# Conditioning weights in pieces under the first feed-forward, input-projection weights under its last down products, blocks of 5, 6 and 6 tiles

## What was changed

- Stage conditioning is gone as a stage. The first feed-forward begins with slices 0 and 1 alone (sh1, sc1), in the buffer of H. The other seven slices (order gt1, gt2, gt3, sh2, sc2, sh3, sc3) are 28 pieces of 256 columns, each loaded behind the weights of one group (groups 2 to 7 and 11 to 32, counted through the blocks) and multiplied behind that group's products; DVE adds the bias.
- The gate rows go through four transposes per half (behind groups 8, 9, 14, 15, 18, 19), a copy by DVE, a store to memory and loads that repeat a row over the partitions; the selection matrix and its products are gone, also at the head of the core stage.
- Tiles are taken in the order 16, 0, 1, ...; SP loads c before x, five tiles of x before the two slices are in, and the other twelve after them. Blocks are 5, 6 and 6 tiles; the sixth tile of block 1 is transposed and modulated behind block 0.
- w_in is no longer loaded in the mixing stage. POOL loads two of its nine parts behind the last group's weights, a third when the gate and up products are done, and the other six one by one between the post norms of the last block. The weights, x and the core stage's buffers share one tensor, AR, for this.

```diff
+COND_J = (2, 5, 8, 3, 4, 6, 7)
+COND_AT = list(range(2, 8)) + list(range(11, 33))
+GATE_AT = (8, 14, 18)
...
+    def piece_pool(V, i):
+        if i >= 2:
+            pool.wait_ge(s["c_mps"], 16 + 2 * (i - 1))
+        cg = piece_cols(i)[1]
+        pool.dma_start(out=V["WC"][i % 2][:, :, :], in_=wc_v[:, :, cg * 128:(cg + 2) * 128]).then_inc(s[wcs[i % 2]], 16)
...
+    def piece_pe(V, i):
+        pe.wait_ge(s["c_modt"], 7 + i)
+        pe.wait_ge(s[wcs[i % 2]], 16 * (i // 2 + 2))
+        for c in range(2):
+            for kc in range(8):
+                x = pe.matmul(V["pps"][:, c, :], lhsT=V["WC"][i % 2][:, kc, c * 128:(c + 1) * 128], rhs=V["scT"][:, kc, :],
+                              start=(kc == 0), stop=(kc == 7))
+            x.then_inc(s["c_mps"], 1)
...
+    PROJ_AT = (("g1",), ("g2",), ("g3",), ("a2",), ("a3",), ("a4",))
...
-            blocks = [list(range(0, 6)), list(range(6, 12)), list(range(12, 17))]
+            blocks = [list(range(0, 5)), list(range(5, 11)), list(range(11, 17))]
...
+                        at = 11 * bi + gi
+                        if gi == 0 and bi:
+                            pe.wait_ge(s["y_sb"], 2 * (q0 + tiles[0]))
+                        if at in COND_AT:
+                            piece_pe(V, COND_AT.index(at))
+                        for kg in range(3):
+                            if at - GATE_AT[kg] in (0, 1):
+                                gate_pe(V, kg, at - GATE_AT[kg])
...
+                    if bi == 0:
+                        transposes(blocks[1][5])
...
+                cond_pool(V)
                 for i in range(33):
...
+                    if i in COND_AT:
+                        piece_pool(V, COND_AT.index(i))
...
+                        if bi == 2:
+                            for r in range(4):
+                                pool.wait_ge(s["st%d" % r], 32)
+                            pool.wait_ge(s["gr_st"], 96)
+                            load_proj("a0")
+                            load_proj("a1")
+                            pool.wait_ge(s["gu_b"], u0 + 132)
+                            pool.wait_ge(s["c_mps"], 16 + 2 * len(COND_AT))
+                            load_proj("g0")
                         for t in blocks[bi]:
                             post_pool(P, t, q0 + t, T[t % 2], mv[t % 2])
+                            if bi == 2:
+                                for name in PROJ_AT[t - blocks[bi][0]]:
+                                    load_proj(name)
...
             def core_pe():
-                pe.wait_ge(s["c_ld"], 48)
-                gate_pe(1, G, GROW, SELc)
-                pe.wait_ge(s["gb_sb"], 8)
-                gate_pe(2, G, GROW, SELc)
-                pe.wait_ge(s["gb_sb"], 12)
                 u = Uses()
```

More of the change, by code:

```diff
@@ new lines, in _emit, with piece_cols, cond_pool @@
+    wc_v = A["w_cond"].rearrange("(kc p) n -> p kc n", p=128)
+    wcs = ("c_wc0", "c_wc1")
+    def piece_cols(i):
+        j, q = COND_J[i // 4], i % 4
+        return j, 8 * j + 2 * q
+    def cond_pool(V):
+        for j in range(2):
+            pool.dma_start(out=V["WC0"][j], in_=wc_v[:, :, j * D:(j + 1) * D]).then_inc(s[wcs[j]], 16)
+    def piece_pool(V, i):
[3 more added lines that the diff above has]
+        pool.dma_start(out=V["WC"][i % 2][:, :, :], in_=wc_v[:, :, cg * 128:(cg + 2) * 128]).then_inc(s[wcs[i % 2]], 16)
@@ L309, in gate_act @@
[L309 to L315 removed]
+        pool.tensor_tensor(out=P["XT"](t), in0=T[:], in1=P["LNB"][:], op=ALU.add).then_inc(s["x_new"], 1)
@@ new lines, in gate_pe, with gate_dve @@
+    def gate_pe(V, k, half):
+        jg = (2, 5, 8)[k]
+        pe.wait_ge(s["c_modt"], 8 + 4 * k + 3)
+        pe.wait_ge(s["gr_sb"], 2 * k + half)
+        for q in range(4):
+            i = pe.transpose(V["pY"][1][0:5, q * 128:(q + 1) * 128], MODT[:, jg * 8 + half * 4 + q, :], identf[:])
+        i.then_inc(s["gr_ps"], 1)
+    def gate_dve(V, k, half):
+        if k or half:
+            dve.wait_ge(s["gr_st"], 16 * (2 * k + half))
+        dve.wait_ge(s["gr_ps"], 2 * k + half + 1)
+        dve.tensor_copy(out=V["GROW"], in_=V["pY"][1][0:5, :]).then_inc(s["gr_sb"], 1)
@@ new lines, in gate_store, with gate_load @@
+    def gate_store(V, k):
+        for half in range(2):
+            sp.wait_ge(s["gr_sb"], 2 * k + half + 1)
+            if k or half:
+                sp.wait_ge(s["gr_st"], 16 * (2 * k + half))
+            sp.dma_start(out=GRS[:, k, half * 512:(half + 1) * 512], in_=V["GROW"]).then_inc(s["gr_st"], 16)
+    def gate_load(dst, k, sample, sem):
+        if not sample:
+            sp.dma_start(out=dst, in_=GRS[0:1, k, :].partition_broadcast(128)).then_inc(s[sem], 16)
+            return
+        for b in range(4):
+            sp.dma_start(out=dst[32 * b:32 * b + 32, :], in_=GRS[1 + b:2 + b, k, :].partition_broadcast(32)).then_inc(s[sem], 16)
@@ L355, in ffn_stage @@
             n0 = 34 * f
-            first = [0, 6, 12, 17]
+            first = [0, 5, 11, 17]
             def subs_of(bi):
```

289 lines of the change are left out of this document (136 added, 153 removed).

## The computation

```
mod = silu(c) @ w_cond + b_cond              # w_cond 1024 x 9216
sh1, sc1, gt1, sh2, sc2, gt2, sh3, sc3, gt3 = split(mod, 9)
x = post_norm(x, swiglu(x*(1+sc1)+sh1, f1_gate, f1_up, f1_down), 1+gt1, 0.5)
h = x*(1+sc2)+sh2
z = h @ w_in                                 # 1024 x 4168: retention, attention and indexer columns
x = post_norm(x, concat(retention(z), sparse_attention(z)) @ w_out, 1+gt2, 1.0)
x = post_norm(x, swiglu(x*(1+sc3)+sh3, f2_gate, f2_up, f2_down), 1+gt3, 0.5)
```

## Where the time went without the edit

| | us |
|---|---|
| three runs | 2702.10, 2826.29, 2875.61; median 2826.29 |
| the profiled execution, its own time | 2695.76 |
| its span on the slowest core (core 7) | 2694.3 |
| first product of the feed-forward | 193.2 |
| end of the gate and up products of blocks 0, 1, 2 | 345.2, 526.6, 700.9 |
| end of the last down product | 748.4 |
| first projection tile's transposes after the stage change (second tile) | 811.5 |
| end of the mixing stage | 1216 |

### One profiled run, no edit

The page is one execution under the profiler, slowest core; times in us unless marked ns, Lnnn a source line. Parts: engine busy times, 40 slices in busy tenths (PEclk is TensorE's granted clock), DMA queues, the critical chain, the costliest instruction groups (busy, mean ns, idle before and its releaser), DMA issues.

```text
span 2694.3 us, 47138 instructions; the slowest of 8 cores (2673.3 to 2694.3 us)
## 1 busy us (share of the span) xinstructions
PE 1896.7 (70%) x15427; PEld 1183.1 (44%) x15427; DVE 1100.0 (41%) x2356; ACT 1194.4 (44%) x2616; POOL 753.8 (28%) x738
## 2 busy tenths in 40 slices
PE   0155999999916887984256553786888878787775
PEld 0133555545403443542123332564665655555664
DVE  0001132242312543550435452666665655666432
ACT  0031132141112453542767684676676767675110
POOL 0001132151232665653023321131312121312411
PEclk9998999999957998995666766899998988889897
DMA  8969736718276877719067736625344352525354
GB/s 198 163 102 132 95 63 91 97 48 110 48 140 106 118 124 120 116 63 135 5 70 78 89 62 155 191 88 185 118 138 157 105 178 86 173 87 196 118 179 164
DMA packets 307936, 315.90 MB, mean 117 GB/s; under 512 B 144923, under 2 KB 238957, under 8 KB 307698
## 3 DMA queue, kind: packets, MB, share of 16 engines
q0 software_dynamic: 227376, 106.20, 33.0%
q1 hardware_dynamic: 80322, 206.68, 23.6%
HBM read 369.53 MB, written 61.02 MB: 160 GB/s over the span
## 4 chain that ended last, share of the span: by engine, by line
PE 44%; DMA 17%; issue 14%; ACT 9%; DVE 8%; POOL 6%; SPq 1%; DVEq 0%; ACTq 0%; POOLq 0%
PE p_G L2024 7%; PE p_pY L414 6%; PE p_pA L396 6%; PE p_G L2043 5%; PE p_pB L400 5%; PE p_Gr L622 5%; DMA s_WGU<-fgs_scratch 4%; DMA s_WC<-w_cond 3%; DMA s_WU<-f1u 3%; PE p_G L1821 2%; DMA y<-s_XF 2%; DVE s_M L1356 2%; DMA s_X<-xin 2%; PE p_IA L1234 2%; ACT s_M L1384 2%
## 5 line engine op out<-in xcount | busy, mean ns | idle before, releaser
L2024 PE MATMUL p_G<-s_xmT,s_WGU 128*128 128x256 bf16 (+1 forms) x3168 | 402.5, 289 | 158.9 <-DMA s_WGU<-fgs_scratch 87.4
L2024 PEld LDWEIGHTS p_G<-s_xmT,s_WGU 128*128 128x128 bf16 x3168 | 312.4, 106 | 231.8 <-issue 182.3
L1356 DVE TENSOR_SCALAR_CACHE_REDUCE s_M<-s_I,s_BS 128x1056 bf16<-128x1056 f32 (+14 forms) x270 | 236.1, 874 | 194.2 <-ACT s_BS L1391 168.3
L1384 ACT ACTIVATE s_M<-s_I,s_BS 128x1024 bf16<-128x1024 f32 (+13 forms) x270 | 222.2, 823 | 33.0 <-POOL s_I L1401 18.7
L396 PE MATMUL p_pA<-s_xmT,s_WG 128*128 128x512 bf16 (+2 forms) x1056 | 191.7, 326 | 48.4 <-DMA s_WU<-f1u 35.8
L464 DVE TENSOR_TENSOR s_H<-s_S,p_pB 128x512 bf16<-128x512 f32 (+2 forms) x132 | 70.0, 531 | 335.0 <-PE p_pB L400 333.0
L445 ACT ACTIVATE s_S<-p_pA 128x512 f32<-128x512 f32 (+2 forms) x132 | 62.3, 473 | 306.4 <-PE p_pA L396 306.2
L1279 ACT ACTIVATE s_R<-p_W 128x1024 bf16<-128x1024 f32 (+4 forms) x180 | 158.3, 887 | 72.1 <-PE p_W L1249 46.9
L2043 PE MATMUL p_G<-s_SR,s_HB 128*128 128x256 bf16 x1496 | 179.7, 281 | 11.8 <-DVE s_Tr L2096 9.9
L2067 ACT ACTIVATE s_S<-p_G 128x256 f32<-128x256 f32 (+1 forms) x198 | 72.3, 366 | 257.9 <-PE p_G L2024 257.1
L400 PE MATMUL p_pB<-s_xmT,s_WU 128*128 128x512 bf16 (+2 forms) x1056 | 185.0, 318 | 0.0
(11 more groups left out here) (219 smaller groups left out, 3247.8 us busy)
## 6 DMA issues: line engine op xcount, KB each, us to landing
s_WGU<-fgs_scratch SPq DMA_DIRECT2D x198, 512.0 KB, 4.5
s_WC<-w_cond POOLq DMA_DIRECT2D x9, 2048.0 KB, 23.2
s_WG<-f1g POOLq DMA_DIRECT2D x33, 512.0 KB, 5.9
s_WU<-f1u POOLq DMA_DIRECT2D x33, 512.0 KB, 7.9
s_X<-xin SPq DMA_DIRECT2D x17, 512.0 KB, 13.3
xs_scratch<-s_X SPq DMA_DIRECT2D x17, 512.0 KB, 2.6
s_Xm<-xs_scratch SPq DMA_DIRECT2D x17, 512.0 KB, 4.4
s_XR<-xs_scratch SPq DMA_DIRECT2D x17, 512.0 KB, 4.7
```

The costliest lines, as they stand in the source:

```text
L1356: dve.tensor_scalar(out=M[:, 0:n1], in0=x[:, 0:n1], scalar1=BS[:, 3:4], scalar2=0.5 * (nk - n1) - TOPK + 0.5, op0=ALU.is_gt, op1=ALU.add, ...
L1384: act.activation(out=M[:, n1:nk], in_=x[:, n1:nk], func=AF.Sign, scale=-1.0, bias=BS[:, 3:4], accum_out=BS[:, 5:6]).then_inc(s["sg"], 1)
L2024: i = pe.matmul(G[u.g % 2][:, 256 * part:256 * part + nt].rearrange("p (l n) -> p l n", n=128), lhsT=WGU[:, slot, part, kc, :], rhs=xmT[:, ...
```

## Forecast, written ahead of the run

PE waits for uncovered transfers from 0 to 193 and 748 to 850 us; the feed-forward is PE-bound except block 0. 149 us by the first projection row's end plus 4 in the core stage: 2695.8 - 153 = 2543 us, range 2515 to 2575.

## Timing with the edit

The kernel now needs 5.2% less time.

The changed kernel takes **2570.6 us** (median of 4 runs, 2568.8 to 2572.7); the ratio to the kernel before (2702.1 and 2718.8 us beside it) is **0.948** (95% interval 0.943 to 0.954). Measured again later, the same kernel takes 2569.1 to 2579.9 us (0.951, 0.947 to 0.955). All times, ratios and profiles here leave out runs in which one die was slowed, as the profiled 2695.8 us does and the earlier median of 2826.3 us does not, though in four of the experiments the cores 4 to 7 still ran a few us behind the others by the end of block 2. Against that profiled execution 125 us are gone, where 153 were forecast.

The account below looks back on a forecast made before the run.

Parts of the forecast that it names:

- Start: Opening of the kernel: two slices and seven tiles take 39.5 us, and the first gate product comes at 64 us instead of 193.
- Block 0: First feed-forward block: its gate products end at 216 us (345 before), with group 4 starting at 144.3.
- some 40: Sign that the forecast is right: one long wait of PE, some 40 us, ahead of group 4.
- At the queue's 10.7: Groups 5 to 8 of the first block come every 10.7 us: 7.1 for a group's loads, 3.6 for a piece.
- some 15 us: Time the store and loads of gt1 have, from group 9 to the first post norm.
- Block 0 to 1: Way between the first two blocks: five down tiles take 51.9 us, and the second block begins at 279 us.
- block 1: Second block: 116.1 us plus pieces and gate halves make 124.9, ending at 404, with the pieces covered by a hair.
- Block 2: Third block: starts at 469 us, gate and up products end at 590.5, six down tiles end at 647.5.
- Rival (a): The queue does not overlap the pieces, so each costs 5.3 us, in all three blocks; 2584 us, chance 0.17.
- rival (b): PE's clock falls at every group, 28 slow starts of 1.55 us cost 43; 2586 us, chance 0.06.
- Entry and first row: Mixing's start: second tile after 20 us, at 684; first row of projections takes 17, ending at 701 instead of 850.1.
- Core stage: Indexer keys: gates gone from PE and ACT, gate-row loads new on the queue; gain 4 us, between 0 and 8.

## Review

### Why the prediction was right, and where its sum was off

The forecast's case is the one that happened, 28 us short of its size. By the table's leads the misses, from one place to the next, are: start 5.8, block 0 4.0, blocks 1 and 2 with their down products 2.1, entry to mixing 6.8, first row a gain of 0.6, core stage 1.8; 20 in all. The slowest core's 8, which is chance, make it 28.

*Start: mis-sized.* 39.5 us were forecast for two slices and seven tiles; the second slice's products started at 45.2. The rate was read from a stretch in which 17 tiles moved beside two slices; now slices are most of it, and at a DMA share of 0.97 the first 46 us moved 183 GB/s, not 221. The 2.05 us for a tile held: two norm vectors out of the way gave 4.2.

*Block 0: right in kind.* The wait ahead of group 4, at 38.4, is the "some 40". Its two pieces cost 3.3 us each (3.6 forecast); with the start 4.5 late it came 6.4 late. "At the queue's 10.7" behind it was the wrong bound: PE works there at 9.8 us a group (slowest core) with 6 us of waits, and the unloaded pieces gave 1.1 us each, not 3.6. That the sum still came out near is luck. The late x tiles cost nothing there, as assumed. The "some 15 us" for gt1 hold with nothing left: DVE waits 8.4 us for the rows, and one group later PE waits too.

*Block 0 to 1, block 1:* 61.9 us pass between the blocks where 63 were forecast; block 1 takes 124.7 us on the slowest core where 124.9 were, and the pieces are covered. *Block 2* has the same work and came out at 122.4 (mean) for 121.2: the piece products take 0.55 us, not 0.46.

*Rival (a)* is out (3 us of 31), *rival (b)* too for the changed kernel: apart from a block's first products, no eight products of 512 columns took 3 us or more in blocks 1 and 2, and the clock is 0.99 there. The Trainium skill (TensorE: Matmul & The Clock Gate, HAM oscillation) describes a kernel that waits for a transfer in every tile and starts each at half clock. That shows in block 0: the eight products behind the waits of 5.28 and 38.4 us took 3.57 us, those behind 0.82 and 1.24 took 1.89. With the down weights spread over four groups such starts were worth some 7 us. The Trainium skill (DMA: Bandwidth & Descriptors, Anatomy of one DMA) gives a transfer a fixed cost of about 2.0 us beside its bytes. That does not add up here: 28 pieces taken away from cover cost 4.3 us each with two in flight, 0.7 more than the 3.6 put for their bytes.

*Entry and first row.* The two tiles and the row gained 26.6 and 22.1 us on the first tile, where 26.8 and 21.6 were forecast for them. What failed is the price taken for the first tile itself: it waits 27.4 us, 7 more than before, behind the last parts of w_in. The forecast put "the last part" into its 20 us for the way to the second tile and left the first tile's wait as it was; two other runs (20.0 and 20.1 us without those parts in the way) put it at 7. In length, from the last down product to the second tile, the entry is 38.5 us where 36.5 were forecast; the other 4.8 of the 6.8 come from working the gain out on the slowest core of before, whose entry was 63.1 us where the mean's was 58.3.

*Core stage: the step that failed in kind.* The gates on PE and ACT were worth nothing at the keys, and the six gate-row loads, named as "new on the queue" and given no price, delayed the keys by 6 us: at the first indexer product the lead is 6.8 less than at mixing's last tile (130.6), not 4 more. At the stage's first store 2 of these are back; at the end all 7 and 2 more in the first profile, 6 of the 7 in the second. That gain is luck as far as the runs show: from that store to the end the kernel before takes 1208.6 us, the changed kernel's two profiles 1201.5 and 1204.7, and the seven other profiles with the same core stage 1206.7 to 1216.0. Keys that came earlier were not seen to bring an earlier end.

### What to carry to other kernels

Work that is held by transfers can go under work that is held by TensorE, and the gain is then the idle stretch itself. Price it by the pace of the fuller of the two, and look at both: here a group takes 11.1 us with six tiles, while its loads land every 11.3. What a transfer costs depends on what stands behind it: the late x tiles cost nothing, the gate rows 6 us ahead of the keys, and one group's delay of the first gate rows 9.5. When a load is moved earlier, ask when its *last* part lands and which load waits behind that.

### What the runs showed that was not expected

- A long wait need not be worth its length: with the down weights spread over four groups PE's longest wait in block 0 fell from 36 us to some 10, all its waits together by 8, and the block's end moved by 2, since behind each of the four new waits PE ran at half clock for a while.
- POOL itself can stand in an issue with nothing in the profile to wait for: 12.1 us at the first piece behind the down weights, 20.7 us at the keys (10.55 before). A full queue would do that; no run shows it.
- The slowest of eight cores stands 10 to 18 us over their mean in most runs, and it is not always the same core: below 10 us only means over cores tell kernels apart, and in the long core stage even the means scatter by 14 us (1201.5 to 1216.0).
